# Modulation sums of three layers as two 64-row sums in two banks, with products of constants in three seams

### Which function is being tuned?

```python
def ada_params(cvec, w, b):
    return jnp.split(jax.nn.silu(cvec) @ w + b, N_MOD, axis=-1)
...
sh1, sc1, gt1, sh2, sc2, gt2 = ada_params(c[:, None, :], w_ada[layer], b_ada[layer])
h = modulate(rmsnorm(x, g_mix), sh1, sc1)      # h * (1 + sc1) + sh1
x = x + gt1 * (...)
```

### What does the change do?

The sums of stages 0, 2 and 3 are each split in two, over partitions 0 to 63 and 64 to 127, which go to banks 4 and 5; VectorE adds bias and first half, then the second half. Stage 2 is saved whole by VectorE, behind one signal. Three seams get products of constants: three ahead of the turns of `x2` and two between its two tiles, three ahead of `m2`, five behind the sums of stage 3. Stage 1 keeps its 128-row sums, in bank 5.

```diff
-            def transposes(stage, src, chunks, first_bank=0, ready=None):
+            def transposes(stage, src, chunks, first_bank=0, ready=None, between=None):
                 for t in range(TT):
+                    if t and between:
+                        between()
...
+            def modulation_halves(hl, stage, parts=range(24), unit=5, steps=None):
+
                 pe.wait_ge(silu_done.sem, silu_done.after(stage, unit))
                 pe.wait_ge(ada_step, steps or (40, 64, 88, 112)[hl])
                 for f in parts:
                     c = slice(f % 8 * P, (f % 8 + 1) * P)
-                    last = mm(ps[:, bank, 2 * f:2 * f + 1], ada_acc(hl, f // 8)[:, c], ones[:, 0:1],
-                              start=True, stop=True)
-                    if hl == 0 and f < 16:
-                        last = mm(ps[:, bank, 2 * f + 1:2 * f + 2], ada_acc(hl, f // 8, 1)[:, c], ones[:, 0:1],
-                                  start=True, stop=True)
+                    for ctx in range(2 if hl == 0 and f < 16 else 1):
+                        for side in range(2):
+                            r = slice(64 * side, 64 * side + 64)
+                            last = mm(ps[:, 4 + side, 2 * f + ctx:2 * f + ctx + 1], ada_acc(hl, f // 8, ctx)[r, c],
+                                      ones[r, 0:1], start=True, stop=True)
                 last.then_inc(ada_turned, 1)
...
-                    modulation(0, "ffn0", range(0, 8), 2, 16)
+                    modulation_halves(0, "ffn0", range(0, 8), 2, 16)
...
-            modulation(0, "ffn0", range(8, 24))
-            transposes("x2", x_tok, KD, ready="x2")
+            modulation_halves(0, "ffn0", range(8, 24))
+            keep_warm(3)
+            transposes("x2", x_tok, KD, ready="x2", between=lambda: keep_warm(2))
...
-            modulation(2, "ffn2", range(16))
-            modulation(2, "ffn2", range(16, 24), bank=5)
+            modulation_halves(2, "ffn2")
+            keep_warm(3)
...
-            modulation(3, "ffn2")
+            modulation_halves(3, "ffn2")
+            keep_warm(5)
             pe.wait_ge(yc_ready, 1)
             zero_products(5)
...
-            act.wait_ge(ada_turned, 5)
-            nc.scalar.activation(mod[:, 2, 16:24, 0], ps[:, 5, 32:48].rearrange("p (f c) -> p f c", c=2)[:, :, 0], ACT.Copy
-                                 ).then_inc(gate_kept, 1)
...
+                low, high = (ps[:, b, 0:48].rearrange("p (f c) -> p f c", c=2) for b in ((5, 5) if hl == 1 else (4, 5)))
+                bias = b_ada[:, hl, c].unsqueeze(2).broadcast_to([P, c.stop - first, n])
+                ins = V.tensor_tensor(mod[:, hl, c, 0:n], low[:, c, 0:n], bias, ALU.add)
                 if end == 24:
-                    ins = V.tensor_copy(mod[:, hl, 16:24, 0:1], src[:, 16:24, 0:1])
+                    ins = V.tensor_copy(mod[:, hl, gate, 0:1], low[:, gate, 0:1])
+                if hl != 1:
+                    link(ins)
+                    ins = V.tensor_tensor(mod[:, hl, c, 0:n], mod[:, hl, c, 0:n], high[:, c, 0:n], ALU.add)
+                    if end == 24:
+                        ins = V.tensor_tensor(mod[:, hl, gate, 0:1], mod[:, hl, gate, 0:1], high[:, gate, 0:1], ALU.add)
                 ins.then_inc(ada_saved, 1)
...
-            save_modulation(2, 4, 0, 16)
+            save_modulation(2, 4)
```

More of the change, by code:

```diff
@@ L432, in build @@
         ada_saved = sem("ada_saved")
-        gate_kept = sem("gate_kept")
         rope_done = sem("rope_done")
@@ L609, in save_gate @@
             def save_gate(hl):
[L611 to L614, removed]
+                pool.wait_ge(ada_saved, (2, 3, 4, 5)[hl])
                 pool.dma_start(gates_dram[0, hl * D:(hl + 1) * D].rearrange("(k p) -> p k", p=P),
@@ L957, in glu, with modulation @@
                     downs(units - 1, n, False, True, at)
-            def modulation(hl, stage, parts=range(24), unit=5, steps=None, bank=None):
-                bank = 4 + hl % 2 if bank is None else bank
+            def modulation(hl, stage):
+                pe.wait_ge(silu_done.sem, silu_done.after(stage, 5))
+                pe.wait_ge(ada_step, (40, 64, 88, 112)[hl])
+                for f in range(24):
+                    c = slice(f % 8 * P, (f % 8 + 1) * P)
+                    last = mm(ps[:, 5, 2 * f:2 * f + 1], ada_acc(hl, f // 8)[:, c], ones[:, 0:1], start=True, stop=True)
+                last.then_inc(ada_turned, 1)
+            def modulation_halves(hl, stage, parts=range(24), unit=5, steps=None):
                 pe.wait_ge(silu_done.sem, silu_done.after(stage, unit))
@@ L1466, in _ @@
             glu("ffn2", 5, True, TT, x_tile, src="m1", rows=work)
-            modulation(2, "ffn2", range(16))
-            modulation(2, "ffn2", range(16, 24), bank=5)
+            modulation_halves(2, "ffn2")
+            keep_warm(3)
             modulated_input("m2")
             pe.wait_ge(ada_saved, 4)
-            pe.wait_ge(gate_kept, 1)
             pe.wait_ge(aux["fourier_in"], 32)
@@ L2626, in _, with save_modulation @@
             b_ada = cols[:, COL_AT["b_ada"]:COL_AT["b_ada"] + 96].rearrange("p (l f) -> p l f", l=4)
-            def save_modulation(hl, part, first=0, end=24, bank=None):
-                dve.wait_ge(ada_turned, 6 if part == 5 else part)
+            def save_modulation(hl, part, first=0, end=24):
+                dve.wait_ge(ada_turned, part)
                 n = 1 if hl else 2
[L2632 to L2636, removed]
-                if end == 24:
-                    ins = V.tensor_copy(mod[:, hl, 16:24, 0:1], src[:, 16:24, 0:1])
+                c, gate = slice(first, min(end, 16)), slice(16, 24)
+                low, high = (ps[:, b, 0:48].rearrange("p (f c) -> p f c", c=2) for b in ((5, 5) if hl == 1 else (4, 5)))
+                bias = b_ada[:, hl, c].unsqueeze(2).broadcast_to([P, c.stop - first, n])
+                ins = V.tensor_tensor(mod[:, hl, c, 0:n], low[:, c, 0:n], bias, ALU.add)
+                if end == 24:
+                    ins = V.tensor_copy(mod[:, hl, gate, 0:1], low[:, gate, 0:1])
[4 more added lines that the diff above has]
+                        ins = V.tensor_tensor(mod[:, hl, gate, 0:1], mod[:, hl, gate, 0:1], high[:, gate, 0:1], ALU.add)
                 ins.then_inc(ada_saved, 1)
```

### What did one profiled run look like?

The page is one execution under the profiler, slowest core; times in us unless marked ns, Lnnn a source line. Parts: engine busy times, 40 slices in busy tenths (PEclk is TensorE's granted clock), DMA queues, the critical chain, the costliest instruction groups (busy, mean ns, idle before and its releaser), DMA issues.

```text
span 2448.1 us, 35270 instructions
## 1 busy us (share of the span) xinstructions
PE 2399.2 (98%) x12646; PEld 2027.2 (83%) x12646; DVE 1919.6 (78%) x2285; ACT 1481.0 (60%) x1808; POOL 108.9 (4%) x157
## 2 busy tenths in 40 slices
PE   8999999999999999998999999999999999999998
PEld 8787889999977788887788878888888888888886
DVE  6667876555578687587896489999999999999998
ACT  4455343555554444465544368787878787878787
POOL 0000000000010001121110000000000000000000
PEclk9999999999999999999999999999999999999999
DMA  7456765656557654585896269898999899999996
GB/s 259 162 179 219 257 242 179 191 162 164 168 154 277 258 207 112 121 119 174 305 376 239 92 241 375 338 369 340 368 344 366 341 358 359 357 351 358 352 355 234
DMA packets 101809, 637.63 MB, mean 260 GB/s; under 512 B 12282, under 2 KB 13749, under 8 KB 33680
## 3 DMA queue, kind: packets, MB, share of 16 engines
q1 hardware_dynamic: 81216, 561.26, 61.4%
q0 software_dynamic: 20496, 75.01, 12.3%
HBM read 630.65 MB, written 1.14 MB: 258 GB/s over the span
## 4 chain that ended last, share of the span: by engine, by line
PE 90%; DVE 6%; ACT 2%; issue 1%; DMA 0%; DVEq 0%; SPq 0%; ACTq 0%
PE ps L730 27%; PE ps L732 26%; PE ps L731 26%; PE ps L880 1%; DVE w_lo L2250 1%; PE ps L967 1%; PE ps L1109 1%; ACT w_hi L1655 1%; PE ps L754 1%; PE ps L1251 1%; PE ps L1136 1%; PE ps L1494 1%; PE ps L1120 1%; ACT hid L2055 1%; DVE h_lo L2955 0%
## 5 line engine op out<-in xcount | busy, mean ns | idle before, releaser
L2250 DVE TENSOR_TENSOR w_lo<-raw,w_hi 128x1024 fp32r<-128x1024 f32 x721 | 877.1, 1231 | 412.8 <-ACT w_hi L1655 387.8
L1655 ACT ACTIVATE w_hi<-raw 128x1024 fp32r<-128x1024 f32 x721 | 755.7, 1059 | 623.3 <-PE ps L732 617.3
L730 PE MATMUL ps<-w_hi,x_hi 128*128 128x512 f32 (+1 forms) x1936 | 742.4, 383 | 7.1 <-DVE x_lo L2267 4.0
L732 PE MATMUL ps<-w_hi,x_lo 128*128 128x512 f32 (+1 forms) x1936 | 726.0, 375 | 0.0
L731 PE MATMUL ps<-w_lo,x_hi 128*128 128x512 f32 (+1 forms) x1936 | 724.9, 374 | 0.0
L730 PEld LDWEIGHTS ps<-w_hi,x_hi 128*128 128x128 f32 x1936 | 365.6, 189 | 90.4 <-issue 16.4
L732 PEld LDWEIGHTS ps<-w_hi,x_lo 128*128 128x128 f32 x1936 | 365.4, 189 | 66.9
L2250 DVE TENSOR_TENSOR w_lo<-big,w_hi 128x1024 fp32r<-128x1024 f32 x336 | 404.3, 1223 | 19.7
L731 PEld LDWEIGHTS ps<-w_lo,x_hi 128*128 128x128 f32 x1936 | 365.9, 189 | 61.8 <-issue 1.2
L1655 ACT ACTIVATE w_hi<-big 128x1024 fp32r<-128x1024 f32 x336 | 357.9, 1065 | 96.2 <-PE ps L732 96.2
L730 PE MATMUL ps<-w_hi,h_hi 128*128 128x512 f32 x760 | 297.3, 391 | 1.2
(11 more groups left out here) (417 smaller groups left out, 2129.0 us busy)
## 6 DMA issues: line engine op xcount, KB each, us to landing
raw<-in_stream SPq DMA_DIRECT2D x361, 1024.0 KB, 4.8
big<-in_stream SPq DMA_DIRECT2D x168, 1024.0 KB, 4.8
big<-in_w_ada POOLq DMA_DIRECT2D x48, 1024.0 KB, 7.5
big<-bias_rows POOLq DMA_DIRECT2D x16, 384.0 KB, 6.5
n_rows<-in_na_rpb POOLq DMA_DIRECT2D x32, 96.0 KB, 6.0
ln_gb<-in_ln_gain POOLq DMA_DIRECT2D x4, 512.0 KB, 5.6
ln_gb<-in_ln_bias POOLq DMA_DIRECT2D x4, 512.0 KB, 6.8
ln_gb<-gate_rows POOLq DMA_DIRECT2D x4, 512.0 KB, 4.7
```

Source lines behind the costliest of these rows:

```text
L730: mm(dst, lhs[0], rhs[0], start=start, stop=False)
L732: return mm(dst, lhs[1], rhs[0], start=False, stop=stop)
L1655: nc.scalar.activation(w_hi[:, m % SPLIT, :], raw(SLOT_OF[b])[:, h * HALF:(h + 1) * HALF], ACT.Copy).then_inc(hi_ready, 1)
L2250: V.tensor_tensor(w_lo[:, m % SPLIT, :], raw(SLOT_OF[b])[:, h * HALF:(h + 1) * HALF], w_hi[:, m % SPLIT, :].bitcast(F32), ALU.subtract).th ...
```

### How fast was the old version?

| | before |
|---|---|
| median of 3 runs | 2454.29 us (2445.97 to 2455.48) |
| the profiled execution's own time | 2449.95 us |
| its span in the profile | 2448.1 us |
| TensorE matmul busy | 2399.2 us (98%) |
| VectorE busy | 1919.6 us (78%) |
| ScalarE busy | 1481.0 us (60%) |
| chain that ended last | PE 90%, DVE 6%, ACT 2% |
| L967 in that chain | 1% |
| mean granted TensorE clock | 0.988 of full speed |

### What was expected?

TensorE, 98% busy and holding 90% of the chain, was taken to set the end; clock gains in sums and turns, less the constants' cost, left 1 to 5 us gained: 2452 us, 8 times in 10 between 2444 and 2476 us.

### Faster or slower?

Slower: a run takes 0.53% more time than it did.

The changed kernel takes 2464.68 us (median of 8, 2461.52 to 2466.14), against 2453.63 us of the kernel before in the same number of runs; the ratio is 1.0053, interval 1.0042 to 1.0064 (the two medians divided give 1.0045). It is slower by half a per cent, clear of the spread.

What follows compares the result with a forecast made beforehand.

Steps and rivals of the forecast that it cites:

- The halves side by side: In the split sums: two half-height sums run side by side, so a sum still costs 0.22 us; nothing gained by itself.
- The strongest rival: In the split sums: halves run one after the other, adding 25 to 40 us, to about 2485 us; no chance of its own.
- The clock: In sums and turns: at full clock, about 2 us less in first seam and stage 3, 1 to 2 early, 2 per seam's turns.
- The milder rival: In the seams: the clock falls anyway and constants cost double, about 2463 us; no chance of its own.
- The price of a constant: On TensorE in the seams: a product of constants costs about 0.94 us, so five in the first seam cost 4.7 us.
- The three constants of stage 2: In stage 2's seam: no cost stated for them; only a wait of about 2.4 us, given back behind it.
- What they hide behind: In stage 3: VectorE's normalization hides only part of five constants, so they eat nearly all the gain there.
- The sum: Whole kernel: 1 to 5 us gained, under 0.2%, less than the spread of the runs before.
- The later save in stage 2: Turns wait for all 24 sums and two more additions, about 2.4 us later; faster turns and first Fourier products return it.

### Why was the prediction wrong?

It forecast 2452 us, a gain of 1 to 5 us; measured were 2464.7 us against 2453.6, slower by a ratio of 1.0053. The seams here are the one ahead of the turns of `x2` (the first), the one of stage 2 and the one of stage 3.

**The main cause.** The 13 products of constants are work on the engine that sets the end, in three seams with little idle time. Put alone into the kernel before, they cost 10.2 us (2461.1 against 2450.9 us, ratio 1.0037); taken out of the change, they leave 2450.8 us, ratio 1.000. In the trace of the change they hold 6.6, 5.4 and 7.1 us of the chain, 19.1 us in all, of which about 5 us came back behind them. With the products left out of the change TensorE waited for VectorE ahead of the turns for 1.3, 2.5 and 0.5 us in these seams, 4.3 us in all: there was room for at most five of the 13, at their price at full clock (0.86 us).

**The halves side by side: right.** The prediction said that two 64-row sums cost as much as one of 128 rows if they overlap. At a granted clock of 1.00, 24 sums as 96 half-height records took 5.6 us, 0.23 us per pair of halves, and a 128-row sum took 0.22 us; a half-height weight load lasted about as long as a full one (medians of the whole runs: 0.188 against 0.192 us), so twice as many were under way at a time. The Trainium skill, page "TensorEngine Tiling (Array Packing)", section "Key Properties", says that different tiles can load weights and multiply in parallel; the trace agrees, with that number. The strongest rival that the prediction named, halves one after the other at 0.44 us and 2485 us, did not happen.

**The clock: the step that failed.** The prediction took as its likeliest case that the clock would stay at full speed through the seams, and counted about 2 us for the sums in the first seam and in stage 3, 1 to 2 us for the early sums of stage 0, and some 2 us for the turns in each seam. No row of the kernel before said that half-height sums or constants would hold it. They did not: in the change it fell to 0.50 amid the sums of the three seams and just behind the early sums, while the records show TensorE busy without a gap; with 128-row sums it had fallen amid all four. The gain on the sums was therefore nil in the three seams (8.3, 6.0 and 7.8 us against about 8.0, 5.5 and 7.4); only the early sums brought what was forecast (about 1.3 us up to the first seam). The turns became faster (16 of them took 2.1 and 1.9 us in stages 2 and 3, against 3.7 and 3.6), and so did five products of zeros in stage 3 (1.2 us against 2.3). That is because they came later: the half clock lasted as long in the change as before, about 10, 7 and 10 us in the three seams, so the constants did not bring the clock back sooner; they filled the slow stretch with work. The milder rival, a clock that falls anyway and constants at double price, 2463 us, was what came in the change; the prediction gave it no chance of its own. With the products left out, the clock did stay at 1.00 nearly to the end of the sums in all three seams, fell then, and the kernel took as long as before (2450.8 us). So full clock in the sums alone would not have made the forecast right.

**The price of a constant: mis-sized.** Estimated at 0.94 us from 26 records of the kernel before, a product of constants is 0.86 us at full clock (four records in 1.72 us), but in these seams 1.31, 1.81 and 1.42 us on average, since most of them ran at half clock. For 13 of them that is 19.1 instead of 12.2 us.

**The three constants of stage 2: put at nothing.** The prediction priced the constants of the first seam and of stage 3, but for stage 2 it counted only the later save and what gives it back. They held 5.4 us of the chain, of which TensorE would have waited 2.5 us anyway. VectorE's normalized tile was ready at 1372.2 us and the turns started at 1375.0 us, behind the constants; up to the first Fourier product that seam took 13.8 us instead of 9.3.

**What they hide behind: overrated.** In stage 3 VectorE's normalization was to hide part of five constants; without them TensorE waited 0.5 us for it there. In the first seam the kernel before ran sums and turns without a gap.

**The sum.** Its own terms (some 4 us won and 4.7 lost in the first seam, 4 won and nearly as much lost in stage 3, 1 to 2 us early, stage 2 even) add up to about 1 us, the low end of its 1 to 5 us.

**The later save in stage 2: right in size.** The prediction gave 2.4 us for waiting for 24 sums and two more additions. With the constants taken out, the first Fourier product came 11.8 us behind the first sum instead of 9.3, 2.5 us later. The faster turns and Fourier products were to give that back. The turns did not (3.7 us, as before); the Fourier products gave back 1.1 us (7.2 instead of 8.3). The whole kernel, by its ratio of 1.000, shows no loss that rises over the spread.

**Would the constants pay if they came in time?** With one of them behind every four sums, the clock stayed at 1.00 through the sums of stage 3, and that seam still took 20.2 us instead of 16.9. So the loss is not only that they came late. In all, that kernel was slower than the change: 2475.8 us, ratio 1.0101.

Left open: the change lies at 1.0053 and the constants alone at 1.0037, with intervals that overlap; whether halves and constants together cost more than the constants alone (1 us by the medians, 4 us by the ratios) was not settled. Nor does any run say why the clock held longer in some seams than in others.

### What carries over to other kernels?

Work that is there only to hold the clock goes onto the engine whose clock it is to hold: it is free only in time in which that engine waits, so look for idle time in the seam first, and price it at the clock that the seam has when the work comes. Then see in the trace whether the slow stretch became shorter; here it did not. A faster engine in a seam is worth only what the next wait leaves: with the clock at full through the sums of the first seam, TensorE just waited for VectorE's normalization, and the half clock moved on to the products behind the seam. And a form of the work that doubles the count of instructions without a row that shows what it does to the clock is no ground for a forecast of the clock.

### What did the runs show of the hardware?

Records of one-column products back to back, without a gap in TensorE's busy time, still ended at half clock. The fall came amid or just behind the sums; in the first seam of the change it came about 2 us behind the first half-height sum (410.68 us; the clock is 0.72 on average from 412 to 414 us and 0.50 after it), while with the constants taken out the 24 sums took 5.6 us, as at full clock nearly throughout. So one profile does not tell where in a seam it falls. Full products of constants put behind the fall did not shorten the half clock: it lasted from about 413 to 423 us in the first seam with them and without.

Alternating half-height sums with full products costs extra at full clock: a product took 1.05 us among the sums against 0.86 us in a row of its own, and 16 half-height records 0.99 us against 0.94 (16 of 96 in 5.63 us). The Trainium skill, page "TensorEngine Tiling (Array Packing)", section "Key Properties", says that a change of the tiling mode drains TensorE; the quarter of a microsecond per product that is seen here fits that, but no run here isolates the switch.
